# Router logits from unnormed rows: scaled router weights, a shift row, and gather inputs split straight from the rows

### Which function is being tuned?

```python
def rms_norm(x, g):
    y = x * lax.rsqrt(jnp.mean(x * x, axis=-1, keepdims=True) + EPS)
    return y * g

def modulate(u, shift, scale):
    return u * (1 + scale) + shift

def grouped_moe(u, w_router, b_router, w_gate, w_up, w_down):      # 16 experts in 4 groups
    s = sigmoid(u @ w_router)
    sb = s + b_router
    # the group with the best sum of its two best experts, then the two best experts in it
    ...
    gates = one_hot(idx) * (s / sum of the two chosen s)
    for e in range(16):
        h = silu(u @ w_gate[e]) * (u @ w_up[e])
        y = y + gates[..., e:e + 1] * (h @ w_down[e])
    return y

# in each layer, after the mixer:
h_l = h_l + g2 * grouped_moe(modulate(rms_norm(h_l, norm2_g), sh2, sc2), ...)
```

### What does the change do?

The transposes read h and not the normed rows u2, so u2T holds h transposed, and ScalarE and VectorE copy it out of PSUM without modulation. VectorE makes router weights times the scale (`wr_scaled`) and router weights times the shift, summed over k (`wr_sum`); a matmul with ones adds `wr_sum` over the partitions and gives each row the same shift row. After the fold, VectorE computes fold times rstd plus shift row for each tile, and the sigmoid reads that from SBUF. `u2_hi` is h times rstd by ScalarE, `u2_lo` is h times rstd minus `u2_hi` by VectorE, and `norm_only` is gone. The modulation columns are loaded a second time with feature k*128+p on partition p: 8 more GpSimd DMAs for each of four columns, 128 elements of 4 bytes in each. The `keep_clock(0, 5)` ahead of the MoE of layer 1 is gone.

```diff
             def route(l):                                   # TensorE
                 for tt in range(NT):
-                    pe.wait_ge(s["u2"], NT * l + tt + 1)
+                    pe.wait_ge(*((h1_ready, 4) if l == 0 else (pool_h, 2 * tt + 2)))
+                    if tt == 0:
+                        pe.wait_ge(s["router"], 2 * l + 1)
+                        mm(psum[5][:, 32:48], cst[:, C_ONES:C_ONES + P], wr_sum, start=True,
+                           stop=True).then_inc(s["router"], 1)
                     for k in range(KC):
                         last = tr(psum[k // 2][:, (k % 2) * T + tt * P:(k % 2) * T + (tt + 1) * P],
-                                  u2[:, tt, k * P:(k + 1) * P], ident)
+                                  h[:, tt, k * P:(k + 1) * P], ident)
...
-            keep_clock(0, 5)
             moe(1)
...
             def route(l):                                   # ScalarE
-                act.wait_ge(s["u2"], NT * l + 1)
-                A(u2_hi[0], u2[:, 0], ACT.Copy).then_inc(s["u2T_act"], 1)
+                act.wait_ge(s["router"], 2 * l + 2)
+                A(shift_row, psum[5][:, 32:48], ACT.Copy)
                 for b in (0, 2):
                     act.wait_ge(s["u2T_ps"], 4 * l + b + 1)
                     for k in (2 * b, 2 * b + 1):
-                        last = modulated(u2T[:, k, :], psum[b][:, (k % 2) * T:(k % 2 + 1) * T], l, k)
+                        last = A(u2T[:, k, :], psum[b][:, (k % 2) * T:(k % 2 + 1) * T], ACT.Copy)
                     last.then_inc(s["u2T_act"], 1)
-                A(u2_hi[1], u2[:, 1], ACT.Copy).then_inc(s["u2T_act"], 1)
+                for tt in range(NT):
+                    act.wait_ge(n_rstd, NT * NORM_MOE[l] + tt + 1)
+                    A(u2_hi[tt].rearrange("p (k m) -> p k m", k=KC), h[:, tt].rearrange("p (m k) -> p k m", k=KC),
+                      ACT.Copy, scale=rstd[:, tt:tt + 1]).then_inc(s["u2T_act"], 1)
                 act.wait_ge(s["logits_ps"], l + 1)
                 A(logT, psum[4][:, 0:T], ACT.Copy).then_inc(s["logits_T"], 1)
-                act.wait_ge(s["logits"], l + 1)
-                A(rs[:, 16:48], psum[5][:, 0:32], ACT.Sigmoid).then_inc(s["scores"], 1)
+                act.wait_ge(s["scores"], 2 * l + 1)
+                A(rs[:, 16:48], rs[:, 242:274], ACT.Sigmoid).then_inc(s["scores"], 1)
...
             def route(l):                                   # VectorE
                 for b in (1, 3):
                     dve.wait_ge(s["u2T_ps"], 4 * l + b + 1)
-                    for k in (2 * b, 2 * b + 1):
-                        last = modulated(u2T[:, k, :], psum[b][:, (k % 2) * T:(k % 2 + 1) * T], l, k)
+                    last = V.tensor_copy(u2T[:, 2 * b:2 * b + 2, :], psum[b][:].rearrange("p (k t) -> p k t", k=2))
                     last.then_inc(s["u2T_dve"], 1)
+
+                def low(tt):
+                    dve.wait_ge(s["u2T_act"], 4 * l + 3 + tt)
+                    V.scalar_tensor_tensor(u2_lo[:, tt].rearrange("p (k m) -> p k m", k=KC),
+                                           h[:, tt].rearrange("p (m k) -> p k m", k=KC), rstd[:, tt:tt + 1],
+                                           u2_hi[tt].bitcast(F32).rearrange("p (k m) -> p k m", k=KC),
+                                           ALU.mult, ALU.subtract)
+
+                low(0)
+                dve.wait_ge(n_rstd, NT * NORM_MOE[l] + NT)
+                dve.wait_ge(s["logits"], l + 1)
                 for tt in range(NT):
-                    dve.wait_ge(s["u2T_act"], 4 * l + 3 * tt + 1)
-                    V.tensor_tensor(u2_lo[:, tt], u2[:, tt], u2_hi[tt].bitcast(F32), ALU.subtract)
-                dve.wait_ge(s["scores"], l + 1)
+                    last = V.scalar_tensor_tensor(t32[:, 16 * tt:16 * tt + 16], psum[5][:, 16 * tt:16 * tt + 16],
+                                                  rstd[:, tt:tt + 1], shift_row, ALU.mult, ALU.add)
+                last.then_inc(s["scores"], 1)
+                low(1)
+                dve.wait_ge(s["scores"], 2 * l + 2)
...
+            def router_weights(l):                          # VectorE, before residual 2 (l=0), after MoE 0 (l=1)
+                scale, shift = mod2N[:, l, 0, :], mod2N[:, l, 1, :]
+                dve.wait_ge(s_rt, 48)
+                V.tensor_tensor(wr_scaled, wr, scale.unsqueeze(2).to_broadcast([P, KC, 32]), ALU.mult)
+                link(V.tensor_tensor(wr_shift, wr[:, :, 0:16], shift.unsqueeze(2).to_broadcast([P, KC, 16]), ALU.mult))
+                V.tensor_reduce(wr_sum, wr_shift.rearrange("p k e -> p e k"), axis=AX.X,
+                                op=ALU.add).then_inc(L["router"], 1)
...
+            def load_natural_columns(n):                    # GpSimd, n = 0 to 2 early, n = 3 after load_columns(3)
+                p, to = COLUMNS[n]
+                for k in range(KC):
+                    j = 2 * (p % 2) + k // 4
+                    pool.dma_start(mod2N[:, p // 6, to, k:k + 1],
+                                   modrow[32 * j:32 * j + 1, bank_of(p), k % 4 * P:(k % 4 + 1) * P]).then_inc(s_col, 16)
```

More of the change, by code:

```diff
@@ L305, in build @@
         brt = area(37, [16], M)
+        wr_scaled = area(26, [KC, 32], M)
+        wr_shift = area(27, [KC, 16], M)
+        wr_sum = area(27.5, [16], M)
+        shift_row = area(27.75, [16], M)
         logT = area(33, [T], M)
@@ L330, in build @@
         lbw = small[:, 352:400]
+        mod2N = small[:, 352:384].rearrange("p (l a k) -> p l a k", l=2, a=2)
         ident = cst[:, C_ID:C_ID + P]
@@ L361, in build @@
         L = dict((n, sem(f"moe_{n}")) for n in (
-            "u2", "u2T_ps", "u2T_act", "u2T_dve", "logits_ps", "logits_T", "logits", "scores", "picked", "ranks", "routed", "h_ready"))
+            "router", "u2T_ps", "u2T_act", "u2T_dve", "logits_ps", "logits_T", "logits", "scores", "picked", "ranks", "routed", "h_ready"))
         pool_u, pool_ps, pool_T, pool_Ta, pool_y, pool_h = (
@@ L833, in route @@
                 for tt in range(NT):
-                    pe.wait_ge(s["u2"], NT * l + tt + 1)
+                    pe.wait_ge(*((h1_ready, 4) if l == 0 else (pool_h, 2 * tt + 2)))
[3 more added lines that the diff above has]
+                           stop=True).then_inc(s["router"], 1)
                     for k in range(KC):
                         last = tr(psum[k // 2][:, (k % 2) * T + tt * P:(k % 2) * T + (tt + 1) * P],
-                                  u2[:, tt, k * P:(k + 1) * P], ident)
+                                  h[:, tt, k * P:(k + 1) * P], ident)
                         if tt == NT - 1 and k % 2:
                             last.then_inc(s["u2T_ps"], 1)
-                pe.wait_ge(s_rt, 48)
                 for k in range(KC):
                     if k % 2 == 0:
-                        pe.wait_ge(*((s["u2T_act"], 4 * l + k // 4 + 2), (s["u2T_dve"], 2 * l + k // 4 + 1))[k // 2 % 2])
+                        pe.wait_ge(*((s["u2T_act"], 4 * l + k // 4 + 1), (s["u2T_dve"], 2 * l + k // 4 + 1))[k // 2 % 2])
                     j = k % 4
-                    last = mm(psum[4][32 * j:32 * j + 32, 0:T], wr[:, k, :], u2T[:, k, :], start=k < 4, stop=k >= 4,
+                    last = mm(psum[4][32 * j:32 * j + 32, 0:T], wr_scaled[:, k, :], u2T[:, k, :], start=k < 4, stop=k >= 4,
                               tile_position=(0, 32 * j), skip_group_check=True)
@@ L1294, in moe @@
                 load_table(ACT.Sigmoid)
-                act.wait_ge(s_col, 96 + 32 * l)
+                act.wait_ge(s_col, 480 + 160 * l)
                 act.wait_ge(s_stored, 16 * EARLY_STORES)
                 route(l)
-                act.wait_ge(s_col, 128)
+                act.wait_ge(s_col, 640)
                 act.wait_ge(s_stored, 16 * len(ROWS))
@@ L1604, in _ @@
                         residual(tt)
+            dve.wait_ge(s_col, 480)
+            router_weights(0)
             for n in range(NT, 2 * NT):
@@ L1624, in norm_mod @@
                 dve.wait_ge(done, before + 8)
[L1627 to L1634, removed]
             def modulated(dst, src, l, k):
@@ L1803, in moe @@
             def moe(l):
-                dve.wait_ge(s_col, 96 + 32 * l)
+                dve.wait_ge(s_col, 480 + 160 * l)
                 route(l)
-                dve.wait_ge(s_col, 128)
+                dve.wait_ge(s_col, 640)
                 dve.wait_ge(s_stored, 16 * len(ROWS))
@@ L1834, in _ @@
             mean_square(NORM_MOE[0])
-            norm_only(NORM_MOE[0], L["u2"], 0)
             for b in ends(len(PLAN) - 1):
@@ L1839, in _ @@
             moe(0)
+            dve.wait_ge(s_col, 640)
+            router_weights(1)
             dve.wait_ge(n_sq, NT * NORM_POOL + NT)
@@ L1856, in _ @@
             mean_square(NORM_MOE[1], (1,))
-            norm_only(NORM_MOE[1], L["u2"], NT)
             moe(1)
@@ L1927, in _ @@
                 pool.dma_start(wr[:, :, 16 * twice:16 * twice + 16],
-                               w_router.rearrange("(p k) e -> p k e", p=P)).then_inc(s_rt, 16)
```

(6 more changed lines are left out.)

### What does the profiler show before the change?

The page is one execution under the profiler, slowest core; times in us unless marked ns, Lnnn a source line. Parts: engine busy times, 40 slices in busy tenths (PEclk is TensorE's granted clock), DMA queues, the critical chain, the costliest instruction groups (busy, mean ns, idle before and its releaser), DMA issues.

```text
span 862.6 us, 9566 instructions
## 1 busy us (share of the span) xinstructions
PE 771.5 (89%) x3919; PEld 402.9 (47%) x3919; DVE 335.1 (39%) x623; ACT 198.6 (23%) x368; POOL 71.9 (8%) x101
## 2 busy tenths in 40 slices
PE   1599999999998899899999879886899999999983
PEld 0276676657555676424335334334543434334331
DVE  2352436658603655603133123214632314223313
ACT  3123224323203553302111012002411102111101
POOL 3100000000072540100000000002100000000000
PEclk9999999999998999999999999999999999999997
DMA  9967757707668947999999999999949999999991
GB/s 353 411 243 294 285 234 292 283 10 293 252 96 273 69 143 266 420 422 421 421 421 421 421 423 421 421 413 414 421 169 423 422 419 422 420 422 420 423 409 52
DMA packets 50047, 285.92 MB, mean 331 GB/s; under 512 B 5136, under 2 KB 6216, under 8 KB 19280
## 3 DMA queue, kind: packets, MB, share of 16 engines
q1 hardware_dynamic: 46720, 277.89, 79.2%
q0 software_dynamic: 3056, 6.81, 5.2%
q10 hardware_dynamic: 224, 0.57, 0.2%
HBM read 284.16 MB, written 1.07 MB: 331 GB/s over the span
## 4 chain that ended last, share of the span: by engine, by line
PE 62%; SPq 13%; DMA 10%; DVE 10%; ACT 3%; issue 2%; ACTq 0%; POOLq 0%; POOL 0%; DVEq 0%
PE bank L904 16%; SPq L517 12%; PE bank L932 9%; DMA sb_ring<-in_w_up 7%; PE bank L576 4%; PE bank L662 3%; PE bank L659 3%; PE bank L634 3%; PE bank L635 3%; PE bank L636 3%; DMA sb_ring<-in_w_mod 3%; PE bank L748 2%; PE bank L885 1%; PE bank L947 1%; PE bank L886 1%
## 5 line engine op out<-in xcount | busy, mean ns | idle before, releaser
L904 PE MATMUL bank<-sb_ring_b,sb_gathered 128*64 128x512 f32 x512 | 142.4, 595 | 9.1 <-DMA sb_ring_b<-in_w_up 4.1
L904 PE MATMUL bank<-sb_ring,sb_gathered 128*64 128x512 f32 x512 | 142.6, 595 | 8.7 <-DMA sb_ring<-in_w_up 6.2
L904 PEld LDWEIGHTS bank<-sb_ring,sb_gathered 128*64 128x64 f32 x512 | 43.9, 137 | 80.3 <-issue 69.0
L904 PEld LDWEIGHTS bank<-sb_ring_b,sb_gathered 128*64 128x64 f32 x512 | 43.9, 137 | 79.2 <-issue 72.4
L932 PE MATMUL bank<-sb_ring,sb_moe_arena 128*64 128x512 f32 x256 | 72.5, 610 | 4.1 <-ACT sb_moe_arena L1271 4.1
L932 PE MATMUL bank<-sb_ring_b,sb_moe_arena 128*64 128x512 f32 x256 | 70.8, 595 | 2.7 <-ACT sb_moe_arena L1271 2.7
L1750 DVE TENSOR_TENSOR sb_moe_arena<-sb_moe_arena,bank 128x512 f32<-128x512 f32 x16 | 17.3, 1079 | 130.1 <-PE bank L904 130.1
L1764 DVE SCALAR_TENSOR_TENSOR sb_moe_arena<-bank,sb_moe_arena 128x512 f32<-128x512 f32 x32 | 22.6, 747 | 109.3 <-PE bank L932 109.3
L576 PE MATMUL bank<-sb_ring,sb_small 128*32 128x512 f32 x384 | 49.0, 636 | 14.5 <-DMA sb_ring<-in_w_mod 14.5
L662 PE MATMUL bank<-sb_mixer_arena,sb_ring 128*128 128x256 f32 (+1 forms) x192 | 57.1, 451 | 0.0
L1267 ACT ACTIVATE sb_moe_split<-sb_moe_arena 128x512 fp32r<-128x512 f32 x32 | 20.2, 631 | 128.3 <-DVE sb_moe_arena L1764 127.9
(11 more groups left out here) (242 smaller groups left out, 1083.2 us busy)
## 6 DMA issues: line engine op xcount, KB each, us to landing
sb_ring<-in_w_mod SPq DMA_DIRECT2D x24, 2048.0 KB, 12.5
sb_ring_b<-in_w_gate SPq DMA_DIRECT2D x32, 1024.0 KB, 20.8
sb_ring_b<-in_w_up SPq DMA_DIRECT2D x32, 1024.0 KB, 21.5
sb_ring<-in_w_down SPq DMA_DIRECT2D x32, 1024.0 KB, 26.6
sb_ring<-in_w_gate SPq DMA_DIRECT2D x32, 1024.0 KB, 26.0
sb_ring_b<-in_w_down SPq DMA_DIRECT2D x32, 1024.0 KB, 26.2
sb_ring<-in_w_up SPq DMA_DIRECT2D x32, 1024.0 KB, 26.1
sb_ring<-in_w_in SPq DMA_DIRECT2D x8, 2048.0 KB, 17.5
```

The source lines that it names most:

```text
L904: last = mm(bank[64 * e:64 * e + 64, :], xT[:, k, at:at + 64], w[e][:, k * F:(k + 1) * F], start=k == 0, stop=k == KC - 1, tile_position=( ...
```

### How fast was the old version?

| what | value |
|---|---|
| median of 3 runs | 864.32 us (863.68 to 864.68) |
| the profiled execution, and its span | 864.44 us, 862.6 us |
| mean granted TensorE clock | 0.986 |
| TensorE matmul busy | 771.5 us (89%) |
| VectorE, ScalarE, GpSimd busy | 335.1 us, 198.6 us, 71.9 us |
| layer 0: last projection matmul of the mixer ends | 337.5 us |
| layer 0: first gate matmul | 363.92 us |
| layer 1: first gate matmul | 635.70 us |
| layer 1: last up weights land | 832.2 us |
| SyncE's longest wait for a gate or up matmul | 25.3 us |

### What did the forecast say?

The experts were taken as bound by the weight stream, absorbing layer 0's routing delay while layer 1's passes one for one. Layer 1's routing +0.7 and late columns +0.3 gave 865.3 us, 8 in 10 between 863.4 and 867.4.

### Did it help?

The kernel now needs 0.97% more time.

The kernel after takes 872.21 us (median of 4 runs, 870.53 to 874.57) where the kernel before takes 864.18 us in the same comparison: a ratio of 1.0097, 95% interval 1.008 to 1.0115. It is slower by about 8 us. The profiled execution took 872.48 us, its span is 870.7 us (before 862.6).

What follows compares the result with a forecast made beforehand.

Steps and rivals of the forecast that it cites:

- The later end of layer 0's routing costs nothing: In layer 0, high and low parts come behind the transposes: routing ends some 2.5 us later, at no cost.
- the ring: Ring of the weight stream, full at 630 to 640 us: time on layer 0's routing is absorbed unless it is drained.
- The size of the high and low parts: Layer 1's routing: two high parts of 1.06 us each before the logits copy, second low part 1.22 us.
- The form of the path in layer 1: Layer 1's routing: logits copy starts 0.5 us earlier, but the chain picking the experts starts 0.7 us later, net.
- The 4-byte columns: Late column loads, 1024 elements of 4 bytes added to the saturated stream: estimated 0.3 us, under 1 us.
- The keep-clock matmuls that were removed: Layer 1: clock falling without them, one of two slower cases; slower by over 0.2% had 0.24 in all.

### Why was the prediction wrong?

The change was predicted at 865.3 us (863.4 to 867.4), the same within 0.2% as the likeliest; it takes 872.2 us, 1.0% slower. The main cause of the measured outcome is a collision of VectorE and GpSimd at the end of layer 0's experts, which is some 4 of the 8 us: an instruction of VectorE that subtracts one SBUF operand from another waited behind a 4.6 us multiply of GpSimd, so that a pair of 1.35 us took 5.62 us. The other cause is layer 1's routing, 2.7 us; the remaining 1.1 us is the wait for late weights that led to the collision.

- **"The later end of layer 0's routing costs nothing" was the step that failed most.** I had 2.5 us of delay, absorbed because the weight stream stays full. It was 4.2 us (first gate matmul at 368.07 in place of 363.85 in the timeline, where the table of the kernel before has 363.92), or 4.8 us counted from the end of layer 0's mixer, and the stream did stay full (421 GB/s from 362 to 400 us, before 422), so the ring was not drained. But a delay absorbed in the sum still moves events against each other. The second half of the last down weights came 0.9 us too late for TensorE, and the last low part of VectorE (the subtraction that leaves the low part of an expert pair's outputs) slid from 0.5 us ahead of GpSimd's multiply of the pool weights to 0.2 us behind its start, and stood still for its length. The kernel before with nothing but a later gather in layer 0 showed the same wait of 0.86 us and the same 5.62 us, and took 867.05 us (ratio 1.0034, 1.0018 to 1.0049); with GpSimd's multiply held back as well it took 863.43 us (ratio 0.9998, 0.998 to 1.0017). With the multiply held back in the kernel after, the pair took 1.35 us again and the time was 868.52 us, where the intervals of the two times still overlap.
  The Trainium skill, "SBUF — State Buffer", section "SBUF: two separate sides", says that VectorE with two SBUF inputs and a GpSimd instruction that reads SBUF share one pair of ports, and that whichever starts first holds it for the whole instruction. The traces agree: the stretched one has two SBUF inputs and ended 0.55 us behind the multiply's end (593.83 and 593.28), while the additions that read one operand from PSUM ran beside the multiply at 0.67 to 0.69 us each.
- **The size of the high and low parts was wrong.** I put each of the two high parts at 1.06 us and the low part at 1.22, the durations of contiguous ones. The new ones read h with a step of 8 elements (32 bytes) and took 2.18, 2.17 and 2.05 us. They are on the path, since ScalarE copies the logits behind both high parts and VectorE picks the experts behind the low part. With the multiply held back and the operands contiguous, they took 1.18, 1.18 and 1.27 us and the pick came 9.83 us behind the pool mixer, in place of 12.59: all 2.7 us of layer 1's loss.
  The Trainium skill, "Advanced Engine Details and Errata", section "SBUF Cachelines", says that accesses which each fall in another 16-byte line pay a penalty; 32 bytes apart, these do, and ScalarE's time went from 1.18 to 2.17 us. The penalty doesn't show in every instruction: in the kernel before, VectorE's multiply with one tensor operand read h with the same step in 1.14 to 1.18 us, less than the 1.22 us of the contiguous subtraction. What the runs show is that the step is the cause; that the lines are, is the page's account.
- **The form of the path in layer 1 was right.** The copies started earlier, as predicted: 3.6 us behind the pool mixer where the modulation started after 5.4, that is 1.8 us gained (I had 1.7). They took 1.21 us where I had 1.93, so that with contiguous parts the order, even with matmuls behind the logits that take 0.4 us longer at the lower clock, costs 0.0 and not the 0.7 us that I forecast.
- **The 4-byte columns cost little**, as predicted (0.3 us): with the loads and their waits alone the kernel took 863.65 us, ratio 0.9992 (0.9969 to 1.0015), which can't tell 0.3 us from nothing. The traces say some 0.5 us, an estimate from 394 to 399 GB/s in place of 416 to 418 while the last of them ran; layer 0's last down matmuls start 241.4 to 241.7 us behind its mixer in the kernels with the loads, and 240.8 to 241.1 in those without.
- **The keep-clock matmuls that were removed are not the cause**, although the granted clock of layer 1's routing fell to 0.66 from 620 to 630 us. Put back, with the multiply held back, they didn't make the kernel faster: it took 870.72 us against 868.52, with intervals that overlap, and in the trace the pick came 2.0 us later behind the pool mixer, because the calls stand ahead of the shift row's matmul. The clock fell all the same, in the idle stretch behind the logits. Without the calls it fell behind an idle stretch of 2.4 us ahead of the logits. The lower clock doesn't explain the 2.7 us either: the fold (the matmuls that add up the logits' partial sums) took 1.04 us in place of 0.62, but with contiguous parts it took 1.03, and the 2.7 us were gone, so the earlier copies pay for those 0.4 us.

The sum can be read on one scale, the time from the end of layer 0's mixer to layer 1's first gate matmul, in one trace of each kernel:

| kernel | us | against before |
|---|---|---|
| before | 298.2 | |
| before, with the loads alone | 298.9 | +0.7 |
| before, with layer 0's gates late | 303.4 | +5.2 |
| the same, with the multiply held back | 299.5 | +1.3 |
| after | 307.0 | +8.8 |
| after, with the multiply held back | 303.4 | +5.3 |
| the same, with contiguous parts | 300.0 | +1.8 |
| after, with the multiply held back and the keep-clock calls back | 304.4 | +6.2 |

The end of the mixer moves by 2.1 us between the traces, from 335.4 to 337.5 us, so starts and medians agree with this table only within that. The 1.8 us of the kernel with contiguous parts are some 0.5 us for the loads and 1.2 us for the late down half.

Open is why the down half is late. It was so, by 0.6 to 1.0 us, in every kernel whose layer 0 gates started at 365.7 us or later, and in neither of the two in which they started at 363.9 and 364.5; the later start alone is shown to be enough, but not by which way it gets through 200 us of a full stream. SyncE issued the last pair's four down loads at the same times before and after (from 546.1 and 546.2 us, the last at 555.2 in both), so the half lost its time between issue and landing.

### What carries over to other kernels?

Slack in a stream absorbs a delay of the sum, and not the order of the events in it: where a long GpSimd instruction starts on a DMA, look how far ahead of it VectorE's next instruction with two SBUF inputs ends, since half a microsecond decided over 4 us here; a wait that puts the long one behind can be free if its result is needed later (ratio 0.9998 here). And a duration is taken from a row with the same step of the operands, or the step is counted as a cost of its own: a fused instruction that takes over a reordering takes over its price as well, and here moved it onto the path.

### What the hardware did that I had not expected

- An instruction of VectorE of 0.69 us took 4.96 us beside a GpSimd multiply of 4.6 us, by waiting out what was left of it. One that started ahead of it kept its 0.7 us.
- ScalarE read 1024 float32 elements per partition in 1.18 us contiguous and in 2.18 us with a step of 32 bytes. VectorE's form with two tensors took 1.27 and 2.06 us; its form with one tensor read the same step in 1.14 to 1.18 us in the kernel before.
- TensorE idled for 2.4 us, worked for 1.2 us at the logits, and then fell to the lower level of its clock (1.2 GHz, granted 0.50 from 624 to 630 us). Behind a second idle stretch of 3.7 us its 12 keep-clock passes took 8.15 us in place of 5.40; the clock was back at 2.4 GHz (granted 1.00) from 634 us.
